# Encoder block: three reorderings in the mixer, transposes moved at the start, and six weight slabs stored at their second use

**Profile.** How to read it: one execution, slowest core, us unless ns; L and a number is a source line. 1 busy time by engine, 2 the same in 40 slices (tenths; PEclk the granted TensorE clock), 3 DMA queues, 4 the chain that set the end, 5 groups by cost and what they waited for, 6 DMA issues and landing times.

```text
span 3279.0 us, 47373 instructions; the slowest of 8 cores (3262.1 to 3279.0 us)
## 1 busy us (share of the span) xinstructions
PE 3170.7 (97%) x16192; PEld 1485.2 (45%) x16192; DVE 1328.8 (41%) x1897; ACT 1282.8 (39%) x2473; POOL 382.4 (12%) x520
## 2 busy tenths in 40 slices
PE   6999989999999999999999999999999999999998
PEld 3444434444444444444444444444444444444443
DVE  2215545512421556542241256563233125656313
ACT  4115637422411564641241254553133127373313
POOL 0002103000000212200000030300000003030000
PEclk9999999999999999999999999999999999999999
DMA  9998993677533333332362333432254242423223
GB/s 213 192 232 190 203 239 104 174 186 176 176 125 123 139 129 123 119 113 103 107 215 84 129 128 127 138 124 102 77 175 153 74 151 104 161 103 142 84 84 135
DMA packets 76121, 463.63 MB, mean 141 GB/s; under 512 B 9072, under 2 KB 9328, under 8 KB 32240
## 3 DMA queue, kind: packets, MB, share of 16 engines
q0 software_dynamic: 52992, 354.84, 37.8%
q1 hardware_dynamic: 22896, 105.76, 9.0%
HBM read 446.28 MB, written 72.35 MB: 158 GB/s over the span
## 4 chain that ended last, share of the span: by engine, by line
PE 84%; DVE 5%; issue 3%; ACT 3%; DMA 3%; POOL 0%; DVEq 0%; ACTq 0%; SPq 0%; POOLq 0%
PE ps L529 82%; PE ps L535 1%; DMA wscr<-wring 1%; DVE uT L1571 1%; ACT uT L1262 1%; DMA wring<-w_in 1%; DMA y<-xres 1%; DMA wring<-up_gla 1%; DVE nmax L1577 1%; DMA xres<-x 1%; DVE state L1657 1%; ACT dump L1079 1%; DVE satmp L1674 0%; DVE uT L1732 0%; DVE uT L1587 0%
## 5 line engine op out<-in xcount | busy, mean ns | idle before, releaser
L529 PE MATMUL ps<-hT,wring 128*128 128x512 bf16 x8704 | 1947.6, 381 | 1.6 <-ACT hT L1060 1.4
L529 PEld LDWEIGHTS ps<-hT,wring 128*128 128x128 bf16 x8704 | 846.4, 98 | 1016.0 <-issue 38.9
L529 PE MATMUL ps<-wring,uT 128*128 128x512 bf16 x3328 | 723.2, 379 | 0.0
L1490 DVE TENSOR_TENSOR uT<-satmp,ps 128x512 bf16<-128x512 f32 x352 | 241.9, 687 | 914.4 <-PE ps L529 864.3
L1121 ACT ACTIVATE satmp<-ps 128x512 f32<-128x512 f32 x352 | 210.0, 598 | 849.3 <-PE ps L529 849.1
L529 PEld LDWEIGHTS ps<-wring,uT 128*128 128x128 bf16 x3328 | 325.1, 98 | 389.3
L503 POOL DMA_DIRECT2D wring<-wscr x307 | 163.1, 531 | 2303.2 <-PE ps L529 2138.3
L1072 ACT ACTIVATE dump<-ps 128x512 bf16<-128x512 f32 x192 | 114.9, 599 | 457.4 <-PE ps L529 454.1
L1436 DVE TENSOR_TENSOR ybuf<-ps,gbuf 128x512 f32<-128x512 f32 x192 | 132.2, 691 | 397.4 <-ACT dump L1072 394.3
L1369 ACT ACTIVATE satmp<-ps 128x512 f32<-128x512 f32 x192 | 112.4, 594 | 266.0 <-PE ps L529 234.9
L529 PE MATMUL ps<-ybuf,wring 128*128 128x512 bf16 (+1 forms) x544 | 132.7, 385 | 31.3 <-DVE ybuf L1698 20.4
(11 more groups left out here) (116 smaller groups left out, 1872.2 us busy)
## 6 DMA issues: line engine op xcount, KB each, us to landing
wring<-wscr POOLq DMA_DIRECT2D x245, 1024.0 KB, 5.9
wscr<-wring SPq DMA_DIRECT2D x47, 1024.0 KB, 14.7
wring<-w_in POOLq DMA_DIRECT2D x35, 1024.0 KB, 18.5
wring<-wscr POOLq DMA_DIRECT2D x28, 768.0 KB, 4.5
wring<-wscr POOLq DMA_DIRECT2D x34, 512.0 KB, 4.3
xres<-x SPq DMA_DIRECT2D x32, 512.0 KB, 7.9
y<-xres SPq DMA_DIRECT2D x32, 512.0 KB, 5.8
wring<-w_out POOLq DMA_DIRECT2D x8, 1024.0 KB, 14.6
```

Of the source, the lines that this page charges most:

```text
L529: return pe.matmul(out, lhsT=lhsT, rhs=rhs, start=start, stop=stop)
L1490: dve.tensor_tensor(out=uT[:, j, h * U:(h + 1) * U], in0=satmp[:, i % 2, :], in1=psb[(base + 2 * (i % 3) + 1) % 8][:], op=ALU.mult).then_i ...
```

**Starting point.**

- time, median of 3 runs: 3276.89 us (3275.16 to 3280.95)
- profiled execution: 3280.66 us, span 3279.0 us
- spans of the cores: 3262.1 to 3279.0 us
- TensorE busy: 3170.7 us (97%)
- VectorE, ScalarE, GpSimd busy: 1328.8, 1282.8, 382.4 us
- moved by DMA: 463.63 MB, mean 141 GB/s
- TensorE idle ahead of the four transposes at 39.98, 41.66, 45.28 and 47.82 us: 3.41, 0.67, 2.60, 1.53 us
- one gate projection of 8 matmuls in the gate stage: 1.73 us

**Computes.**

```python
def swiglu(h, w_in, w_out):
    a, b = jnp.split(h @ w_in, 2, axis=-1)
    return (jax.nn.silu(a) * b) @ w_out

# x: (4096, 1024) per core, d_ff 2816, chunks of 64 frames, 256 memory rows
x = x + 0.5 * rms_norm(swiglu(rms_norm(x, ffn1_pre_g), ffn1_w_in, ffn1_w_out), ffn1_post_g)
h = rms_norm(x, mix_pre_g)
q, k, v, g_out, f_low, p_in, xq, gates = split(h @ w_in)
o   = gla_chunked(q, k, v, log_sigmoid(f_low @ w_fu + b_f) / 16)   # 4 heads, chunk-causal state
y_a = (rms_norm(o per head) * silu(g_out)) @ w_up_gla
y_b = multiscale_pool(p_in, w_pool, pool_scale) @ w_up_pool        # windows 2, 4, 8, 16
y_c = memory_cross_attention(xq, rms_norm(mem), w_mem_kv) @ w_up_xattn
g0, g1, g2 = sigmoid(gates)
x = x + rms_norm((g0 * y_a + g1 * y_b + g2 * y_c) @ w_o, mix_post_g)
x = x + 0.5 * rms_norm(swiglu(rms_norm(x, ffn2_pre_g), ffn2_w_in, ffn2_w_out), ffn2_post_g)
x = rms_norm(x, final_g)
```

**Modification.** Five things change. The first tile's transposes of half 1 move from behind hidden chunk 1 to behind chunks 2 and 3. The scores of memory block 1 move ahead of a wait and a projection and take accumulators 6 and 7; other projections change accumulators and places to suit, and ScalarE copies the probabilities of block 0 before the last pooled projection. From gate step 16 on, TensorE makes the gate projection of step n + 1 ahead of the branch projection of step n. ScalarE squares the last block of the next stage two chunks earlier and takes sigmoid 10 ahead of the head norm. The mixer's first six slabs are no longer stored at their first use: the second half of the first tile casts them from float32 again and stores them then.

```diff
--- before.py
+++ after.py
@@ -118,7 +118,7 @@
 AHEAD = ()
 NEXT_AT = (17, 18, 19, 21)
 NEXT_BANK = (0, 1, 2, 0)
-FIRST_USE = tuple(range(22))
+FIRST_USE = tuple(range(6, 22))
 
 
 def keeping(plan):
@@ -358,7 +358,7 @@
             if f == 2:
                 return {4: (0,), 5: (1, 2), 6: (3,)}.get(i, ())
             if kv:
-                return {1: (0, 1, 2, 3)}.get(i, ())
+                return {2: (0, 1), 3: (2, 3)}.get(i, ())
             return {0: (0,), 1: (1,), 2: (2, 3)}.get(i, ())
 
         def bank_base(stage, m):
@@ -838,11 +838,11 @@
                 project(3, wp, 0, "p", 0)
                 after("q", u, 3)
                 project(4, wp, 1, "p", 1)
+                prev_freed(6)
+                prev_freed(7)
+                scores(1, 6, 7)
                 pe.wait_ge(dve_done, V["la", u, 2])
                 project(0, wp, 2, "p", 2)
-                after("p", u, 0)
-                prev_freed(6)
-                scores(1, 3, 6)
                 pe.wait_ge(dve_done, V["la", u, 3])
                 project(5, wp, 3, "p", 3)
                 P["slab used", ip] = P.n
@@ -851,23 +851,23 @@
                 pe.wait_ge(*slot_fill(iv))
                 after("p", u, 1)
                 project_t(4, wv, 0, "v", 0, 0)
-                prev_freed(7)
-                project_t(7, wv, 1, "v", 1, 0)
+                after("p", u, 0)
+                project_t(3, wv, 1, "v", 1, 0)
                 read_memory(0, 2)
                 after("p", u, 2)
                 scores(2, 0, 1)
                 after("p", u, 3)
                 project_t(5, wv, 2, "v", 2, 0)
-                probs_t(1, 3)
+                probs_t(1, 6)
                 after("v", u, 0, 0)
                 project_t(4, wv, 3, "v", 3, 0)
                 P["slab used", iv] = P.n
                 wk, ik = next_slab()
                 pe.wait_ge(*slot_fill(ik))
-                after("v", u, 1, 0)
                 project(7, wk, 0, "k", 0)
                 read_memory(1, 6)
                 after("av", u, 0)
+                after("v", u, 1, 0)
                 scores(3, 2, 3)
                 after("v", u, 2, 0)
                 project(5, wk, 1, "k", 1)
@@ -1017,7 +1017,10 @@
                     up_map(2 * c - 5)
                 head_squares(1)
                 for n in range(10, 24):
-                    up_gate(n)
+                    if n <= 16:
+                        up_gate(n)
+                    if 16 <= n < 23:
+                        up_gate(n + 1)
                     up_map(n)
                     if n in NEXT_AT:
                         b = NEXT_AT.index(n)
@@ -1303,15 +1306,15 @@
                 pooled(0, 3)
                 pooled(1, 4)
                 pooled(2, 0)
-                exps(1, 3, 6)
+                exps(1, 6, 7)
+                probs(0, 1)
                 pooled(3, 5)
-                probs(0, 1)
                 value(0, 0, 4)
-                value(1, 0, 7)
+                value(1, 0, 3)
                 attended(0, 2)
                 exps(2, 0, 1)
                 value(2, 0, 5)
-                probs(1, 3)
+                probs(1, 6)
                 value(3, 0, 4)
                 for hh in range(4):
                     decays(hh)
@@ -1384,10 +1387,12 @@
                     gate_sigmoid(2 * c - 6)
                     square_o(u, c, bk[2])
                     gate_sigmoid(2 * c - 5)
-                pre(nx, un, 3)
+                    if c == 5:
+                        pre(nx, un, 3)
+                gate_sigmoid(10)
                 head_rstd(1)
                 rstd_x(nx, un, 0, 4, 0)
-                for n in range(10, 24):
+                for n in range(11, 24):
                     gate_sigmoid(n)
                     if n - 1 in NEXT_AT:
                         next_hT(NEXT_AT.index(n - 1))
@@ -1628,7 +1633,7 @@
                 forget_out(3)
                 normed(0)
                 chunk_sums(0)
-                largest(1, 3, 6)
+                largest(1, 6, 7)
                 chunk_sums(1)
                 chunk_sums(2)
                 normed(1)
```

**Outcome.** The edit saved 0.6% of the run time.

The changed kernel took 3252.8 us in the middle of nine executions (3248.15 to 3287.92 us), the kernel before 3277.7 us; the ratio is 0.994 with a 95% interval of 0.9917 to 0.9962. So it is faster, by 20 to 25 us, where 39 us were forecast. Seven further executions, in which all four cores of one die had a mean clock of 0.82 to 0.96 and which took 3353 to 3821 us, are left out, and such executions of the other kernels too. In the profiled execution (3275.79 us) cores 0 and 1 were granted 0.81 of the TensorE clock from 56 to 195 us, which cost them some 26 us.

What follows compares the result with a forecast made beforehand. TensorE, busy for 97% of the span, was taken to pace every engine, so only its idle time could be won: 4 + 16 - 3 + 16 + 6 = 39 us, giving 3238 us, 8 times in 10 between 3224 and 3260 us.

Steps and rivals of the forecast that it cites:

- a gain of 13 us: Moving six stores out of the first mixer half: 16 us won there, less 3 us in the second half.
- 3 us of new waiting: Second mixer half, reading slabs as float32 and storing them: 3 us lost, DMA being busy for half its first stage.
- its own way of ending slower: Second half's six slabs outrun DMA while stores hold five ring slots: 3290 us; chance of slower 0.03.
- The first mixer half: Late part, DMA-bound: six 1 MB stores moved out, about 30 us of DMA time; 14 us plus 2 us of clock.
- The gates: Gated-output wait, 20.4 us, filled by a 1.73 us gate projection in eight halves: 14 us, plus 2 us from ScalarE.
- The scores of memory block 1, moved ahead: 10.3 us pooled-evacuation wait goes, most returns before the memory read; earlier probabilities copy gives 0.7 us per half: 6 us.
- The start, with half 1's transposes behind chunks 2 and 3: Two hidden chunks run during the other half's norms, where TensorE idles 8.2 us; later ScalarE squares leave 4 us.

**Why the prediction was right in its direction and wrong in its size.**

The main cause of the outcome: the reorderings of the mixer and of the start are worth the whole gain (with them alone, and all slabs stored at their first use, a mean core took 3237.8 us against 3272.0 us before), and moving six stores of weight slabs from the first mixer half to the second takes 4 to 5 us of it back. Alone that move makes the kernel slower, a ratio of 1.0041 (1.0023 to 1.0059). The forecast had it as a gain of 13 us, in a gain of 39 us in all; the slowest core gained 25 us, and the mean core 29 us.

- **The step that failed: "3 us of new waiting" in the second mixer half.** The forecast put the reading and storing of the six slabs there at that price. It cost 13.4 us: that half took 164.0 us up to the output projection (w_o), and 150.6 us with the stores left in the first half. The forecast took DMA's share of 0.5 in that stage for room, though its own way of ending slower set 54 us of DMA time against 27 us free (12 MB at its 212 GB/s are 57 us). The six slabs, read as float32 and stored, brought it to 1.00 of the engines' time, 66 us in place of 28 us. A slab took 27 us to land and its store 20 us more, so each of the five slots was held for 47 us, and GpSimd stood 9 us before each load until a store gave a slot back. When the same slabs were read as float32 but not stored in this half, it took 153.7 us, so the stores made 10.3 us and the doubled reads 3 us. Whether the stores cost by holding slots or by their bytes was not told apart.
- **What that step left out: an order on another engine.** GpSimd issues the loads and makes the window sums, in one order. With a load late behind a store, the sums were late too; they began 40 to 43 us into the half in place of 27.6 us. On core 6 TensorE waited 5.9 us for them and then ran at 0.5 of its clock for 6.8 us. With the sums one slab earlier in GpSimd's order the half took 157.4 us: 6.6 of the 13.4 us, and a part of the stores' 10.3 us. The way of ending slower that the forecast named, six slabs outrunning DMA while stores hold the slots, is what happened, at 13 us and not at the 52 us that lie between its 3290 us and the forecast's 3238 us.
- **The first mixer half: 16 us forecast, 8.9 us measured** as the worth of moving the stores (178.7 us to the next half with them in place, 169.8 us with them moved; 7.4 us by two further kernels with the same first half, and 4.9 us with no reordering, 179.4 to 174.5 us). The direction was right and the size was off: six stores of 1 MB are some 30 us of DMA time, but the late part stayed at a DMA share of 1.01, and TensorE still waited 3.8 us for up_gla on core 4. The reorderings alone gained only 0.7 us in this half, with a DMA share of 1.01 in its late part as well; that DMA sets its time follows from these shares and was not tested by itself.
- **The gates: 2 us per half forecast, 2.6 us measured** in each later half (50.2 to 47.6 us from the second head squares to w_o). The forecast filled the wait for the gated output with a gate projection of 1.73 us. Where the clock had stayed up before, the stretch took 49.1 us, so the filled wait is worth 1.5 us, 1.3 us of it idle time (2.9 to 1.6 us). The other 1 us, on average, is the granted clock, which the forecast had nothing of here: before, it fell to 0.5 for 3.4 us or more at the wait in 28 of 48 later halves (six on each of eight cores), and with the gate part alone in none. Alone this part gave a ratio of 0.9944 (0.992 to 0.9967). The Trainium skill, TensorE: Matmul & The Clock Gate, Part 1, says that the array's clock is halved when it has been idle and comes back with work; the traces agree in that each such stretch began during the second of two waits of TensorE or within 1.3 us behind it.
- **The scores of memory block 1, moved ahead: 0.7 us per half forecast, 1.1 us measured** in each later half (54.7 to 53.6 us up to the first state update). The 1.3 us wait for ScalarE's evacuation of the pooled projection went, and as forecast part of it came back in front of the memory read: two waits of 0.6 us each became one of 1.3 us.
- **The start, with half 1's transposes behind chunks 2 and 3: 4 us forecast, 5.9 us measured** (281.9 to 276.0 us; 4.8 to 5.3 us by four other kernels with the same start). The two hidden chunks run at 36.6 and 41.8 us on core 4, inside what was idle time; the clock is at 0.5 for 3.4 us on seven cores and 6.8 us on the eighth, in place of 10.2 to 13.7 us before.

Put together for the mean core: forecast, 4 at the start, 19 in the first half, 0 in the second and 16 in the six later halves; measured, 6, 10, a loss of 10 (3.5 won by the reorderings, 13.4 lost by the slabs), 22, and 1 behind it. A gain in the later halves that was taken too low hid part of the 19 us that the first tile did not give.

**What to carry to other kernels.**

A DMA share of 0.5 over a stage is no room for work whose deadlines are close together: count the bytes that must land by each deadline, and ask what every slot waits for before its next load can be issued: time to land plus time to store, divided by the number of slots, is the step at which loads can follow each other (here 9.4 us). Before moving a transfer, find the engine that issues it and read what stands behind it in that engine's order; here half of the loss was arithmetic on GpSimd that waited behind a load. If a store has to leave a full stretch, look for one with slack: in the next tile's first half the same six reads and stores cost at most 1 us. That kernel was still no faster than with all stores left where they were (3249.7 against 3247.9 us).

**What the runs showed of the hardware.**

- Two waits of TensorE close together, of 0.6 or 0.95 us and of 2.3 us, went with 3.4 us or more at half clock in 28 of 48 later halves and with none in the other 20; one wait of 1.64 us at the same place went with none in 48. So a shortened wait can be worth more than its length: here 1.3 us of idle time and, on average, 1 us of clock.
- In the profiled execution of the changed kernel two cores, 0 and 1, were granted 0.81 for 139 us while core 2, with the same work, had 1.00. Core 0 started 558 matmuls in it, core 2 660:

```profile
56.00:195.00 139.00, 139.00 (x558) 59.94 (x557) 27.61 (x41) 27.69 (x47) 6.87 (x13) 0.81 0.88 190
```

```profile
56.00:195.00 139.00, 138.31 (x660) 65.03 (x672) 32.32 (x48) 32.19 (x54) 7.93 (x15) 1.00 0.99 216
```

  The Trainium skill, TensorE: Matmul & The Clock Gate, Part 1, tells of a current limit that takes a whole die to 13/16 of the clock, that is 0.81, once three of its cores run dense matmuls. This trace shows that level, but on two cores of a die and for a short while, with all eight cores dense throughout. By that sentence the whole kernel would run at it; in the nine executions counted here no core's mean clock was below 0.985.
- A load that takes its data as float32 lands late in a full stretch: those of the second half landed 27 us after their issue, against a median of 18.5 us for such loads over the kernel before. The Trainium skill, DMA: Bandwidth & Descriptors, section Issuing engines are not separate DMA queues, says that queues of different engines run on the same 16 DMA engines; the shares agree, 68.6% for GpSimd's queue and 30.7% for SyncE's, which fill the engines together. But with the six stores left out the loads still took 26 to 27 us to land, so the stores did not make that landing time.
